# Gated-delta solve of the second block: where three convolutions and the query-key products are issued, and the piece numbers of the turns and the solve

**Profiler page.** One profiled execution on the slowest core, in us unless ns is written; L12 is line 12 of the kernel. 1 busy time (PEld: TensorE's weight loads), 2 busy tenths in 40 slices (PEclk: granted clock), 3 DMA queues, 4 the chain that ended last, 5 costly groups with the idle time before them and its releaser, 6 DMA issues.

```text
span 3083.1 us, 60004 instructions
## 1 busy us (share of the span) xinstructions
PE 2991.7 (97%) x23663; PEld 2475.6 (80%) x23730; DVE 2136.6 (69%) x3048; ACT 1698.6 (55%) x2246; POOL 38.9 (1%) x39
## 2 busy tenths in 40 slices
PE   8899999999999889999999899999999999999998
PEld 7878999999998789989998787777777777777654
DVE  7976444555667855756599997777777777777655
ACT  6644344666645433644444685445656656566676
POOL 1000000000000200000000000000000000000000
PEclk9899999999999999999999999999999999999999
DMA  6255565444473333536555425656665665656554
GB/s 228 70 199 205 171 186 176 150 145 148 129 277 95 121 110 110 178 110 199 204 173 175 134 90 198 200 190 199 196 197 188 198 193 193 203 186 204 197 200 150
DMA packets 143960, 529.87 MB, mean 172 GB/s; under 512 B 16992, under 2 KB 17760, under 8 KB 142048
## 3 DMA queue, kind: packets, MB, share of 16 engines
q1 hardware_dynamic: 141120, 515.57, 51.7%
q10 hardware_dynamic: 2592, 10.68, 1.0%
HBM read 521.99 MB, written 4.19 MB: 171 GB/s over the span
## 4 chain that ended last, share of the span: by engine, by line
PE 80%; DVE 13%; ACT 2%; DMA 2%; issue 2%; POOL 0%; DVEq 0%; SPq 0%; ACTq 0%; POOLq 0%
PE ps L299 29%; PE ps L2835 22%; PE ps L2764 17%; DVE mem L271 4%; DVE mem L3141 2%; DMA mem<-weights 2%; PE ps L440 1%; DVE mem L3144 1%; PE ps L911 1%; PE ps L1926 1%; PE ps L1311 1%; PE ps L1343 1%; DMA mem<-experts 1%; ACT rounded L264 1%; PE ps L1914 1%
## 5 line engine op out<-in xcount | busy, mean ns | idle before, releaser
L271 DVE TENSOR_TENSOR mem<-mem,rounded 128x1024 bf16<-128x1024 f32 x940 | 1143.6, 1226 | 690.5 <-ACT rounded L264 677.5
L264 ACT CAST rounded<-mem 128x1024 fp32r<-128x1024 f32 x940 | 979.1, 1046 | 907.6 <-PE ps L299 278.3
L299 PE MATMUL ps<-rounded 128*128 128x256 f32 x3168 | 445.5, 289 | 13.7 <-DVE mem L271 13.7
L299 PE MATMUL ps<-rounded,mem 128*128 128x256 bf16 x3168 | 418.3, 277 | 0.9 <-DVE mem L2564 0.5
L299 PE MATMUL ps<-mem,rounded 128*128 128x256 bf16 x3168 | 404.0, 274 | 8.1 <-DVE mem L271 8.1
L299 PEld LDWEIGHTS ps<-rounded 128*128 128x128 f32 x3168 | 396.2, 190 | 17.6 <-issue 14.4
L299 PEld LDWEIGHTS ps<-rounded,mem 128*128 128x128 bf16 x3168 | 297.9, 97 | 58.0 <-issue 1.9
L299 PEld LDWEIGHTS ps<-mem,rounded 128*128 128x128 bf16 x3168 | 301.9, 98 | 51.4 <-DVE mem L271 7.7
L2835 PE MATMUL ps<-rounded 128*128 128x512 f32 x1024 | 336.5, 442 | 2.1 <-DVE mem L3188 2.1
L3170 DVE TENSOR_TENSOR mem<-mem,ps 128x512 f32<-128x512 f32 x392 | 268.3, 684 | 52.3 <-PE ps L2835 43.5
L2925 ACT CAST mem<-mem 128x1024 bf16<-128x1024 f32 x204 | 213.3, 1046 | 162.9 <-DMA mem<-experts 72.1
(11 more groups left out here) (444 smaller groups left out, 2741.4 us busy)
## 6 DMA issues: line engine op xcount, KB each, us to landing
mem<-experts SPq DMA_DIRECT2D x512, 512.0 KB, 4.1
mem<-weights SPq DMA_DIRECT2D x440, 512.0 KB, 3.7
mem<-x_t SPq DMA_DIRECT2D x4, 512.0 KB, 10.3
mem<-x_rows SPq DMA_DIRECT2D x1, 2048.0 KB, 10.8
mem<-cmp_w_k ACTq DMA_DIRECT2D x4, 512.0 KB, 4.8
mem<-cmp_w_v ACTq DMA_DIRECT2D x4, 512.0 KB, 5.9
h_rows<-mem SPq DMA_DIRECT2D x1, 2048.0 KB, 10.1
mem<-h_rows ACTq DMA_DIRECT2D x1, 2048.0 KB, 7.7
```

Source lines behind the costliest of these rows:

```text
L264: self.nc.scalar.copy(self.parts(r % SLOTS)[0], self.raw(r % RAW)).then_inc(self.high_done, with_skipped(c))
L271: self.nc.vector.tensor_tensor(wl, self.raw(r % RAW), wh.bitcast(F32), ALU.subtract).then_inc(self.low_done, with_skipped(c))
L299: mm = self.nc.tensor.matmul(self.ps[:, bank, half * 256:half * 256 + 256], a, b, start=(part == 0 and n == 0), stop=(part == PIECES - 1 a ...
```

**Starting point.**

| | before |
|---|---|
| median of 3 runs | 3084.96 us (3084.43 to 3085.99) |
| profiled execution, its own time | 3084.91 us |
| its span in the trace | 3083.1 us |
| busy share PE / PEld / DVE / ACT / POOL | 97 / 80 / 69 / 55 / 1% |
| the chain that ended last, by engine | PE 80%, DVE 13%, ACT 2%, DMA 2%, issue 2% |
| one piece on TensorE, 24 matmuls of L299 (chain) | 2.73 us |
| 16 level products, L1914 or L1926, in the later levels (chain) | 1.79 us |
| one convolution on DVE (L2267 and three of L2270) | 0.35 + 1.52 us |
| one split, DVE L271 | 1.23 us |
| the solve's levels on TensorE, L1914 and L1926 | 1085.88 to 1210.01 us |
| TensorE's first turn of the mixed heads, L2012 | starts at 1399.08 us |
| granted clock 1070 to 1090 / 1090 to 1110 / 1110 to 1210 us | 0.91 / 0.83 / 1.00 |

**Task.**

```python
qkv = _causal_conv_silu(jnp.concatenate([b_q, b_k, b_v], axis=-1), gdn_conv_w[l])   # 2048 channels, 4 taps
gq = _l2norm(qkv[..., :nqk].reshape(b, s, 4, 128))
gk = _l2norm(qkv[..., nqk:2 * nqk].reshape(b, s, 4, 128))
gv = qkv[..., 2 * nqk:].reshape(b, s, 8, 128)
...
def _gated_delta(q, k, v, beta, g):
    ...
    L = jnp.exp(jnp.where(incl, gc[..., :, None] - gc[..., None, :], -jnp.inf))
    M = eye + jnp.where(strict, jnp.einsum('...td,...sd->...ts', k * beta, k) * L, 0.0)
    u = triangular_solve(M, v * beta[..., None], ...)
    w = triangular_solve(M, kb * jnp.exp(gc)[..., None], ...)
    a_qk = jnp.einsum('...td,...sd->...ts', q, k) * L          # the query-key products
    ...
```

**Change tried.** Three of VectorE's convolutions (groups 12, 13 and 14) move from between the solve's first steps into its levels; with them the SiLUs of groups 12 to 15 on ScalarE move to later level steps. The query-key products are issued by TensorE after the first level's product and multiplied in by VectorE one step later. The turns, the products and the solve stand two pieces later in the stream (the last two turns eight pieces). The tile `um` lies in another place, so that it no longer overlaps the input of the convolutions, and VectorE's waits for GpSimd's last two convolutions go.

```diff
-CM, UM, TM, QM = 14336, 16384, 18432, 20480
+CM, UM, TM, QM = 14336, 6144, 18432, 20480
...
-AT_BETA, AT_GC, AT_GR, AT_QK, AT_KK, AT_FIRST, AT_LEVELS = 3, 9, 11, 28, 30, 32, 36
-AT_TURN = (15, 15, 23, 23, 31, 33, 43, 45)
+AT_BETA, AT_GC, AT_GR, AT_QK, AT_KK, AT_FIRST, AT_LEVELS = 3, 9, 11, 30, 32, 34, 38
+AT_TURN = (17, 17, 25, 25, 33, 35, 51, 53)
...
+        def query_keys(tt):
+            for h in range(BQH):
+                q_at, k_at = h * T + tt * P, (BQH + h) * T + tt * P
+                mm = nc.tensor.matmul(ps[:, 6 + tt, h * P:(h + 1) * P], qkt[:, k_at:k_at + P], qkt[:, q_at:q_at + P],
+                                      start=True, stop=True)
+            mm.then_inc(qk_sum, 1)
...
-                mm = nc.tensor.matmul(ps[:, 6 + tt, h * P:(h + 1) * P], qkt[:, k_at:k_at + P],
-                                      qkt[:, q_at:q_at + P], start=True, stop=True)
             mm.then_inc(kk_sum, 1)
...
-            pe.wait_ge(n_ready, 4)
+            pe.wait_ge(n_ready, 2)
...
                 if lv > 1:
+                    if lv == 2:
+                        pe.wait_ge(qk_read, TT)
...
                 mm.then_inc(du_sum, 1)
+                if p == AT_LEVELS:
+                    for tt in range(TT):
+                        query_keys(tt)
...
(ScalarE)
-        upto(25)
+        upto(26)
         act.wait_ge(ss_in, 1)
...
-        upto(29)
+        upto(31)
         convolved(5)
...
-                if i in (0, 2):
+                if i in (3, 5):
                     upto(AT_LEVELS + 2 * i + 1)
-                    convolved(6 + i // 2)
+                    convolved(6 + i // 4)
...
(VectorE)
-        upto(22)
+        upto(24)
         dve.wait_ge(copied, 4)
...
-        upto(23)
+        upto(25)
         v(nc.vector.tensor_reduce(th(small["ss"]), x4, AX.X, ALU.add))
         v(ts_(small["ss"], small["ss"], EPS, None, ALU.add), ss_in)
+        upto(26)
         convolve(8)
+        upto(27)
...
-            upto(25 + tt)
+            upto(27)
         for j in (9, 10, 11):
             convolve(j)
-        upto(28)
+        upto(30)
         for f in range(2):
             dve.wait_ge(kk_sum, f + 1)
-            for b, dst in ((4 + f, nm), (6 + f, am)):
-                two = half(dst, f).rearrange("p (h r s) -> p h r s", h=BQH, r=2)
-                v(tt_(two, ps[:, b, :]..., two, ALU.mult), n_ready)
-        upto(29)
+            v(by_product(nm, f, 4 + f), n_ready)
+        upto(31)
         eye = k.ident.unsqueeze(1).to_broadcast([P, 8, P])
         dve.wait_ge(conv_pool, 2)
         for f in range(2):
             level_mask(0, f)
-            upto(30 + f)
+            upto(32 + f)
         for f in range(2):
             v(tt_(m3(half(tm, f)), eye, m3(half(cm, f)), ALU.subtract), t_done)
-            convolve(12 + f)
+            upto(34 + f)
         for f in range(2):
             dve.wait_ge(first_turned, f + 1)
-            dve.wait_ge(conv_pool, 3 + f)
-            if f == 1:
-                j = 14
-                dve.wait_ge(k.bank_free, drained(7))
-                ...
             v(tt_(m3(half(um, f)), eye, m3(wide(4 + 2 * f)), ALU.subtract), u_done)
             level_mask(1, f)
-            upto(32 + f)
+            upto(36 + f)
...
                     level_mask(lv + 1, f)
-                if i in (7, 9):
-                    tt = (i - 7) // 2
+                if i == 1:
+                    for tt in range(TT):
+                        dve.wait_ge(qk_sum, tt + 1)
+                        v(by_product(am, tt, 6 + tt), qk_read)
+                if i in (0, 2, 3):
+                    convolve(12 + max(0, i - 1))
+                if i in (8, 9):
+                    tt = i - 8
                     dve.wait_ge(copied, 8)
```

More of the change, by code:

```diff
@@ L1777, in second_mixers @@
          "gc_rows rows_read diffs exps small_exp values_scaled").split())
-    (kk_sum, n_ready, c_ready, q_sum, q_copied, du_sum, t_done, u_done, first_turned, u_turned) = (k.sem("gs_" + n) for n in (
-        "kk_sum n_ready c_ready q_sum q_copied du_sum t_done u_done c0_turned u_turned").split())
+    (kk_sum, n_ready, c_ready, q_sum, q_copied, du_sum, t_done, u_done, first_turned, u_turned, qk_sum, qk_read) = (k.sem("gs_" + n) for n in (
+        "kk_sum n_ready c_ready q_sum q_copied du_sum t_done u_done c0_turned u_turned qk_sum qk_read").split())
     (vn_sum, vn_ready, kd_ready, o_sum, s_sum, s_ready, ks_sum, r_ready, qs_sum, qs_read, o0_out, o1_out) = (
@@ L1888, in tensor @@
             for h in range(BQH):
-                q_at, k_at = h * T + tt * P, (BQH + h) * T + tt * P
+                k_at = (BQH + h) * T + tt * P
                 mm = nc.tensor.matmul(ps[:, 4 + tt, h * P:(h + 1) * P], qkt[:, k_at:k_at + P], qkt[:, k_at:k_at + P],
                                       start=True, stop=True)
-                mm = nc.tensor.matmul(ps[:, 6 + tt, h * P:(h + 1) * P], qkt[:, k_at:k_at + P],
-                                      qkt[:, q_at:q_at + P], start=True, stop=True)
             mm.then_inc(kk_sum, 1)
@@ L2271, in convolve, with by_product @@
                   conv if n == 2 else None)
+        def by_product(dst, f, b):
+            two = half(dst, f).rearrange("p (h r s) -> p h r s", h=BQH, r=2)
+            return tt_(two, ps[:, b, :].rearrange("p (h s) -> p h s", h=BQH).unsqueeze(2).to_broadcast(
+                [P, BQH, 2, P]), two, ALU.mult)
         def level_mask(lv, f):
@@ L2386, in vector @@
                   ALU.mult), normed)
-            upto(25 + tt)
+            upto(27)
         for j in (9, 10, 11):
             convolve(j)
-        upto(28)
+        upto(30)
         for f in range(2):
             dve.wait_ge(kk_sum, f + 1)
-            for b, dst in ((4 + f, nm), (6 + f, am)):
-                two = half(dst, f).rearrange("p (h r s) -> p h r s", h=BQH, r=2)
-                v(tt_(two, ps[:, b, :].rearrange("p (h s) -> p h s", h=BQH).unsqueeze(2).to_broadcast(
-                    [P, BQH, 2, P]), two, ALU.mult), n_ready)
-        upto(29)
+            v(by_product(nm, f, 4 + f), n_ready)
+        upto(31)
         eye = k.ident.unsqueeze(1).to_broadcast([P, 8, P])
```

**Outcome.** Run time stayed within half a per cent, down by 0.28%.

| | before | after |
|---|---|---|
| median of 13 runs | 3084.43 us (3079.50 to 3085.99) | 3074.56 us (3072.79 to 3078.52) |
| ratio after / before | | 0.9972, 95% interval 0.9966 to 0.9979 |
| profiled execution, its own time | 3084.91 us | 3077.65 us |
| its span in the trace | 3083.1 us | 3075.9 us |
| start of the values' first products (end of the levels) | 1212.6 us | 1210.2 us |

The kernel is faster: the medians differ by 9.9 us (0.32%), and the ratio with its interval says 0.28%. The two profiled executions differ by 7.2 us in span, and the same 7.2 us (1411.49 less 1404.29) are there when the mixers' last turns are done, so all of the change lies ahead of that point. A difference of 0.6 us is there before anything that the change moved: 32 matmuls that start at 984.96 us in the kernel before start at 984.37 us after.

A forecast was written before the change was run, and what follows sets the result against it. The prediction took TensorE as held up by a chain through VectorE; of 23 us some 19 return, less 2.5 us of losses, 16 to 17 us faster: 3068.5 us, range 3060 to 3078.

The forecast's parts named there:

- a chain through VectorE: Where the change acts, ahead of the solve's levels: TensorE is held up by VectorE work, which also splits the weights.
- about 23 us of waits and lost clock: From 1000 to 1100 us: four TensorE waits (4.22, 3.56, 3.60, 5.04), 3.0 us small waits, 2.0 and 2.2 us low clock.
- Some 19 back: Ahead of the levels: of 23 us of TensorE waits and low clock, some 19 return.
- The reason given for holding 4 us back: In the stretch with 23 us to recover, only some 19 return, as VectorE stays over 80% busy there.
- which fills waits with products that have to be done anyway: Between turns and solve: two added pieces, 5.5 us of TensorE and 2.5 us of VectorE work, fill waits.
- The slower outcome that the forecast named: Waits ahead of solve only move; end loses 5.5 us cover, levels stall three times 1.5 us: 3093 us; slower's chance 0.04.
- nearly free: In the levels: about 4 us VectorE idle per step hold a 1.9 us convolution; only first second-level transposes stall, 1.5 us.
- The end of the mixers: Last VectorE chain gets two pieces less cover, but two splits leave it; perhaps 1 us lost.
- The gain passes through: From the levels to the end of the mixers TensorE is the chain, so the gain should reach the end.
- the undisturbed 1.87 us: VectorE time of each of three convolutions taken from ahead of the solve, 5.6 us together.

**Why the forecast was right in direction, and short in one step.**

The change made the kernel 9.9 us faster (3084.43 to 3074.56 us, ratio 0.9972, interval 0.9966 to 0.9979). The forecast was 3068.5 us, 16 to 17 us faster, in a range of 3060 to 3078. The gain is about 60% of the forecast one.

**The main cause.** The three convolutions left the stretch of VectorE ahead of the solve's first level, and two weight splits stand there instead. With the convolutions moved and the query products and the shift left out, the kernel was 12.4 us faster (3071.97 against 3084.36 us); the query products moved alone did nothing that can be seen (3085.12 against 3084.36 us), and the two-piece shift alone did not help either (3085.11 against 3082.99 us). The traces show how: before, VectorE ran a single weight split between 1069.9 and 1087.1 us, because convolutions, steps of the solve and a 2.17 us wait for GpSimd stood between the splits. Each late split kept a weight buffer, the next weights came late, ScalarE's casts waited 8.58 and 6.98 us for them, and ScalarE's copy of the first level's products, behind these casts, started 7.5 us after the products' end. TensorE waited 3.60 and 5.04 us and came out of both at the low clock. With the convolutions in the levels the cast waits 2.08 us and none of TensorE's waits there is over 0.2 us. VectorE was as busy in these 17.2 us as before (14.60 against 14.42 us), but with splits. With the convolutions went the 2.17 us wait for GpSimd, the SiLUs of four groups and the last two turns moved to later steps, and two splits took the place of the first two convolutions. The 12.4 us are shown for all of this together; what each part is worth alone stays open.

**The reading of what bounded the stage: right.** The forecast named a chain through VectorE, which also splits the weights, and counted about 23 us of waits and lost clock that could come back. The trace has 26.0 us, since the clock fell behind three waits and not two: left out were the slow matmuls behind the first (1.97 us for 8 turns against 1.04, and 1.91 and 1.82 us for the two groups behind them). Much of it was there to be had: with three of ScalarE's calls two pieces earlier the changed kernel is 18.9 us faster than before (3064.10 against 3082.99 us).

**"Some 19 back": the term that was too large.** Ahead of the levels 9.4 us came back: 19.45 us of waits and 6.6 of lost clock became 13.33 and 3.3. The reason given for holding 4 us back was not the right one either. VectorE was to stay over 80% busy; between 1000 and 1110 us it was busy for 73% before and after, and when ScalarE's steps were reordered it ran 94% busy from 1030 to 1070 us while TensorE's waits fell further.

**The two pieces put between the turns and the solve, "which fills waits with products that have to be done anyway": this step failed.** It was part of the 19 us expected back. The shift brought new waits for those that it filled. The first turns no longer waited 4.22 us; in their place TensorE waited 2.00 and 2.05 us for splits. Where 3.56, 0.31 and 1.36 us had stood before the solve, 2.01, 0.99, 3.06 and 3.22 us came. The kernel before with the shift alone shows these same six waits. The cause is in the calls of ScalarE that issue its casts of the weights up to a given piece: that piece went up with the turns, so the beta sigmoid and the copies behind the turns came after two more casts, and casts wait for weights. The copies of the third and fourth turns had started right behind the transposes (at 1029.82 us); now they started at 1037.52 us, 4.7 us behind them, and VectorE's norms after that. The forecast's sum looked at the pieces of TensorE and not at what stands between ScalarE's casts. With these calls put two pieces earlier TensorE's waits fell from 15.04 to 4.80 us and the kernel to 3064.1 us. That is 7.5 us less than the moved work without the shift (3071.55 us, beside the same 3082.99 of before), so the idea of filling waits holds once ScalarE's steps stay where they were. The slower outcome that the forecast named had half of this mechanism, waits that only move because they hang on ScalarE's calls and on the weights' arrival; the shift alone behaved that way, at 3085.11 us. (Its price was added up wrongly: the 5.5 us of cover and three stalls of 1.5 us on top of 3085 give 3095 us, not 3093.)

The Trainium skill (PSUM — Partial Sum Buffer, section "Engine vs sequencer instructions") says that the queues of ScalarE and VectorE are strictly first in, first out. This case's trace agrees: the sigmoid of beta, which waits for no other engine there, started only at 1010.68 us, behind a cast that had waited 2.70 us, a copy and the load of its function table.

**The moved work "nearly free": right, with the size a little low.** In the levels TensorE lost 1.71 us once, at the first second-level transposes, where 1.5 was forecast; two later steps lost about 0.3 us each. From the end of the first half's first level to the values' products the levels took 2.1 us longer, the 16 query products themselves (1.79 us in either place) not counted. The 1.71 us are the price of the query products, which bought nothing by themselves: with the convolutions moved and not the products that wait is not there.

**The end of the mixers: near the forecast.** Some 1 us was put down for the two pieces of cover that the last gates lose; the trace has 0.7 us. TensorE's first turn of the mixed heads starts 7.9 us earlier than before (1391.18 against 1399.08 us), the piece behind it 7.2 us earlier (1393.54 against 1400.75). Two splits left that chain, as forecast.

**The gain passes through: right.** The traces are 7.2 us apart behind the last turns of the mixed heads, and 7.2 us apart at the end.

What stays open: how much the shift cost in the whole change. The moved work without it was 11.4 us faster, with it 9.9; the intervals (0.9946 to 0.9974 and 0.9966 to 0.9979) overlap. In the traces the values' products start 5.3 us earlier without it, at 1199.4 us against 1210.2 less the 5.5 us of two pieces; but up to 3.1 us of that is the profiled execution of the changed kernel, which was that much above its median. Open too is how the gain divides between the convolutions that left and the splits that took their place.

**What to carry to other kernels.**

When an engine both feeds a stream and does side work, read the distance between two of its feeding instructions, not only its busy share: here 17 us with a single split, VectorE 84% busy in them, went with 12 us that came back when splits took the convolutions' place. When a step moves to a later piece, every engine's call that stands ahead of it moves too; check for each in-order engine which small step another engine waits for, and issue that step ahead of the bulk work that may itself wait for data. Measure a move and a shift that come together one by one: here the move gave all the gain, and the shift, which took ScalarE's small steps along, gave nothing until these were put back; then the kernel gained a further 9 us (18.9 against 9.9 us below the kernel before).

**What the runs showed of the hardware.**

VectorE and GpSimd slow each other. In the kernel after, a convolution that else takes 0.35 and 1.52 us on VectorE took 0.70 and 1.94 while GpSimd ran its own (VectorE's timeline, then GpSimd's):

```profile
1017.11 0.70 DVE L2277 TENSOR_SCALAR mem<-mem 128x256 f32<-128x256 f32 x1
1017.84 1.94 DVE L2280 SCALAR_TENSOR_TENSOR mem<-mem 128x253 f32<-128x253 f32 x3
```
```profile
1010.20 0.60 POOL L2257 TENSOR_TENSOR mem<-mem 128x253 f32<-128x253 f32 x1
...
1011.68 2.74 POOL L2257 TENSOR_TENSOR mem<-mem 128x254 f32<-128x254 f32 x1
...
1016.17 1.48 POOL L2257 TENSOR_TENSOR mem<-mem 128x255 f32<-128x255 f32 x1
```

A GpSimd multiply took 0.60 us while VectorE waited, and one of nearly the same size 2.74 us when VectorE's 2.29 us product over 2048 columns began 0.01 us ahead of it; it then ended 0.46 us after that product. The Trainium skill (SBUF — State Buffer, section "SBUF: two separate sides") says that the two share a port pair as an exclusive lock, held for a whole instruction. This trace agrees: the 2.74 us are the 2.29 us of VectorE's product and most of the multiply's own 0.60 us. The forecast priced each moved convolution at the undisturbed 1.87 us; in the kernel before, one of the three was slowed, by 0.23 us (the three steps of the one at 1074.28 us took 1.75 us instead of 1.52).

TensorE's clock followed its waits unevenly. After an idle 3.06 us 16 transposes took 3.38 us, after 3.22 us 16 products took 2.81 us, and after 1.67 us 16 took 1.97, the time at the full clock. In the kernel before, the products behind a 5.04 us wait took 3.79 us, but the pieces behind 3.56 us ran at full speed (1.05 us for 8). The two levels of the clock are 1.2 and 2.4 GHz, and the granted clock of a window that mixes both lies between: 0.91 from 1040 to 1060 us of the kernel after and 0.83 from 1050 to 1070 us.
